# Moving the statistics of a LayerNorm from one convolution into the next projection

### What does this kernel compute?

```
def conformer_conv(u, b_glu, w_dw, b_dw, g_ln, b_ln):
    u = u + b_glu                     # u: projection output, 1024 columns
    a, gte = jnp.split(u, 2, axis=-1)
    h = a * jax.nn.sigmoid(gte)
    h = lax.conv_general_dilated(h, w_dw, ..., feature_group_count=512) + b_dw   # 31 taps, causal
    h = layer_norm(h, g_ln, b_ln)     # mean and variance over the 512 channels
    return jax.nn.swish(h)
```

### Which lines change?

The LayerNorm operations are split into two lists. The statistics (fp32 sums, squares, variance, square root, reciprocal) become nine groups, issued in the next chunk's projection, one at each of three places per ct: after the `a` matmuls, after the gate matmuls and after the halo matmuls. Their sums go to the PSUM banks PR[0] and PR[1] in place of two of PA, and the squares to `t2` in place of `t1`. The normalisation operations stay in the convolution, and one is issued after every second matmul. After the last chunk both lists follow one another, in the order as before.

```diff
--- before.py
+++ after.py
@@ -625,30 +625,52 @@
         OP("dve", "tensor_copy", out=w_dw_bf[:, :, 0:31], in_=w_dw, r=[c_vecs], w=[wdb_R])
         finish_wb()
         mh512 = mhalf1[:].to_broadcast([128, 512])
-        def ln_ops(c, col0):
+        def ln_stats_groups(c):
+            s_ap, s_R = PR[0][:], PR_R[0]
+            q_ap, q_R = PR[1][:], PR_R[1]
+
+            def mm_s(ct):
+                return lambda: OP("pe", "matmul", s_ap, lhsT=onesf[:], rhs=yb[:, ct, :], start=(ct == 0), stop=(ct == 3),
+                                  r=[y_R[ct], c_onesf], w=[s_R])
+
+            def sq(ct):
+                return lambda: OP("act", "activation", out=t2, in_=yb[:, ct, :], func=AF.Square, r=[y_R[ct]], w=[t2_R])
+
+            def mm_q(ct):
+                return lambda: OP("pe", "matmul", q_ap, lhsT=onesf[:], rhs=t2, start=(ct == 0), stop=(ct == 3), r=[t2_R, c_onesf], w=[q_R])
+            g = []
+            g.append([mm_s(0), mm_s(1), mm_s(2), mm_s(3), sq(0)])
+            g.append([mm_q(0), sq(1)])
+            g.append([mm_q(1), sq(2)])
+            g.append([mm_q(2), sq(3)])
+            g.append([mm_q(3),
+                      lambda: OP("dve", "tensor_scalar", out=lnm, in0=s_ap, scalar1=1.0 / 512, scalar2=None, op0=ALU.mult, r=[s_R], w=[lnm_R]),
+                      lambda: OP("dve", "tensor_tensor", out=lnv, in0=lnm, in1=lnm, op=ALU.mult, r=[lnm_R], w=[lnv_R])])
+            g.append([lambda: OP("dve", "scalar_tensor_tensor", out=lnv, in0=q_ap, scalar=1.0 / 512, in1=lnv, op0=ALU.mult, op1=ALU.subtract,
+                                 r=[q_R, lnv_R], w=[lnv_R]),
+                      lambda: OP("dve", "tensor_scalar", out=lnv, in0=lnv, scalar1=1.0, scalar2=EPS, op0=ALU.mult, op1=ALU.add,
+                                 r=[lnv_R], w=[lnv_R])])
+            g.append([lambda: OP("act", "activation", out=lnv, in_=lnv, func=AF.Sqrt, r=[lnv_R], w=[lnv_R])])
+            g.append([])
+            g.append([lambda: OP("dve", "reciprocal", out=lnv, in_=lnv, r=[lnv_R], w=[lnv_R])])
+            return g
+
+        def ln_norm_ops(c, col0):
             ops = []
-            s_ap, s_R = next_pa()
-            q_ap, q_R = next_pa()
             A = ops.append
-            for ct in range(4):
-                A(lambda ct=ct: OP("pe", "matmul", s_ap, lhsT=onesf[:], rhs=yb[:, ct, :], start=(ct == 0), stop=(ct == 3),
-                                   r=[y_R[ct], c_onesf], w=[s_R]))
-            for ct in range(4):
-                A(lambda ct=ct: OP("act", "activation", out=t1, in_=yb[:, ct, :], func=AF.Square, r=[y_R[ct]], w=[t1_R]))
-                A(lambda ct=ct: OP("pe", "matmul", q_ap, lhsT=onesf[:], rhs=t1, start=(ct == 0), stop=(ct == 3), r=[t1_R, c_onesf], w=[q_R]))
-            A(lambda: OP("dve", "tensor_scalar", out=lnm, in0=s_ap, scalar1=1.0 / 512, scalar2=None, op0=ALU.mult, r=[s_R], w=[lnm_R]))
-            A(lambda: OP("dve", "tensor_tensor", out=lnv, in0=lnm, in1=lnm, op=ALU.mult, r=[lnm_R], w=[lnv_R]))
-            A(lambda: OP("dve", "scalar_tensor_tensor", out=lnv, in0=q_ap, scalar=1.0 / 512, in1=lnv, op0=ALU.mult, op1=ALU.subtract,
-                         r=[q_R, lnv_R], w=[lnv_R]))
-            A(lambda: OP("dve", "tensor_scalar", out=lnv, in0=lnv, scalar1=1.0, scalar2=EPS, op0=ALU.mult, op1=ALU.add, r=[lnv_R], w=[lnv_R]))
-            A(lambda: OP("act", "activation", out=lnv, in_=lnv, func=AF.Sqrt, r=[lnv_R], w=[lnv_R]))
-            A(lambda: OP("dve", "reciprocal", out=lnv, in_=lnv, r=[lnv_R], w=[lnv_R]))
             for ct in range(4):
                 A(lambda ct=ct: OP("dve", "tensor_tensor", out=t2, in0=yb[:, ct, :], in1=lnm, op=ALU.subtract, r=[y_R[ct], lnm_R], w=[t2_R]))
                 A(lambda: OP("dve", "tensor_tensor", out=t2, in0=t2, in1=lnv, op=ALU.mult, r=[t2_R, lnv_R], w=[t2_R]))
                 A(lambda ct=ct: OP("act", "activation", out=CVT[:, ct, col0:col0 + 512], in_=t2, func=AF.Silu, bias=b_ln[:, ct:ct + 1],
                                    scale=g_ln[:, ct:ct + 1], r=[t2_R, c_vecs], w=CV_R[4 * c:4 * c + 4]))
             return ops
+
+        pending_stats = []
+
+        def pop_stats():
+            if pending_stats:
+                for f in pending_stats.pop(0):
+                    f()
 
         pending_ln = []
         for c in range(4):
@@ -665,10 +687,12 @@
                     for k in range(8):
                         OP("pe", "matmul", dst_ap, lhsT=WB[:, k, cbase + 128 * ct: cbase + 128 * (ct + 1)], rhs=xnT[:, cb, k, 32:544],
                            start=(k == 0), stop=(k == 7), r=[W_R[k]] + xr_main, w=[dst_R])
+                    pop_stats()
                 for (off, cbase) in ((0, 0), (32, 512)):
                     for k in range(8):
                         OP("pe", "matmul", PH[:, off:off + 32], lhsT=WB[:, k, cbase + 128 * ct: cbase + 128 * (ct + 1)],
                            rhs=xnT[:, cb, k, 0:32], start=(k == 0), stop=(k == 7), r=[W_R[k], xnT_R[cb][4]], w=[PH_R])
+                pop_stats()
                 pipeB.tick(pendingB)
                 OP("act", "activation", out=t1, in_=g_ap, func=AF.Sigmoid, bias=b_g[:, ct:ct + 1], r=[g_R, c_vecs], w=[t1_R])
                 OP("dve", "scalar_tensor_tensor", out=hT[:, ct, 32:544], in0=a_ap, scalar=b_a[:, ct:ct + 1], in1=t1,
@@ -679,6 +703,8 @@
                 OP("dve", "tensor_scalar", out=hT[:, ct, 0:32], in0=hT[:, ct, 0:32], scalar1=halo_mask[:, c:c + 1], scalar2=None,
                    op0=ALU.mult, r=[hT_R[ct], c_vecs], w=[hT_R[ct]])
             pipeB.drain(pendingB)
+            while pending_stats:
+                pop_stats()
             for ct in range(4):
                 acc_ap, acc_R = PR[ct % 2][:], PR_R[ct % 2]
                 for hf, (k0, nk) in enumerate(((0, 16), (16, 15))):
@@ -689,14 +715,18 @@
                         k = k0 + kk
                         OP("pe", "matmul", acc_ap, lhsT=dg[:, hf, kk, :], rhs=hT[:, ct, 2 + k:514 + k], start=(k == 0), stop=(k == 30),
                            r=[dg_R[hf], hT_R[ct]], w=[acc_R])
-                        if pending_ln:
+                        if pending_ln and k % 2 == 1:
                             pending_ln.pop(0)()
                 for f in pending_ln:
                     f()
                 pending_ln = []
                 OP("act", "activation", out=yb[:, ct, :], in_=acc_ap, func=AF.Identity, bias=b_dw[:, ct:ct + 1],
                    r=[acc_R, c_vecs], w=[y_R[ct]])
-            pending_ln = ln_ops(c, col0)
+            pending_stats.extend(ln_stats_groups(c))
+            pending_ln = ln_norm_ops(c, col0)
+        tail = [f for grp in pending_stats for f in grp] + pending_ln
+        del pending_stats[:]
+        pending_ln = tail
         early = [p2_init_A] + prep_pieces(0, scA)
         while pending_ln or early:
             if pending_ln:
```

### What did one profiled run look like?

One profiled execution on the slowest core, in us unless ns is written; L12 is line 12 of the kernel. 1 busy time (PEld: TensorE's weight loads), 2 busy tenths in 40 slices (PEclk: granted clock), 3 DMA queues, 4 the chain that ended last, 5 costly groups with the idle time before them and its releaser, 6 DMA issues.

```text
span 1643.1 us, 21857 instructions; the slowest of 8 cores (1631.9 to 1643.1 us)
## 1 busy us (share of the span) xinstructions
PE 1351.2 (82%) x6912; PEld 612.2 (37%) x6912; DVE 806.3 (49%) x1340; ACT 684.0 (42%) x890; POOL 86.9 (5%) x182
## 2 busy tenths in 40 slices
PE   1889876959596617989888888878899999999996
PEld 0344333424242303534333333334444444444442
DVE  2677563544444545553252222214456665566568
ACT  3444553323212014646657777753522222222223
POOL 2111111101000010000000000001100000000002
PEclk9999987979797857979989999999999999999999
DMA  8232533100000010000000001008212221222104
GB/s 258 71 125 65 180 94 135 43 12 15 2 1 0 1 35 12 1 1 1 1 1 1 1 27 39 27 15 280 77 52 77 78 103 52 77 78 103 52 27 180
DMA packets 32208, 98.45 MB, mean 60 GB/s; under 512 B 3376, under 2 KB 4016, under 8 KB 32048
## 3 DMA queue, kind: packets, MB, share of 16 engines
q1 hardware_dynamic: 32096, 97.06, 18.0%
HBM read 88.66 MB, written 8.39 MB: 59 GB/s over the span
## 4 chain that ended last, share of the span: by engine, by line
PE 65%; DVE 12%; ACT 10%; issue 6%; DMA 4%; SPq 1%; POOL 1%; DVEq 0%; ACTq 0%; POOLq 0%
PE ps_PA L147 33%; PE ps_PR L147 26%; DVE sb_ARENA L147 10%; ACT sb_ARENA L147 8%; PE ps_PT L147 5%; DVE sb_R L147 2%; SPq L147 1%; DMA sb_ARENA<-x_loc 1%; DMA sb_ARENA<-w_m 1%; PE ps_PH L147 1%; DMA sb_R<-w_in 1%; ACT sb_CVT L147 1%; POOL sb_st L147 1%; ACT sb_R L147 0%; DVEq L142 0%
## 5 line engine op out<-in xcount | busy, mean ns | idle before, releaser
L147 ACT ACTIVATE sb_ARENA<-ps_PA 128x1024 bf16<-128x1024 f32 (+1 forms) x368 | 347.3, 967 | 208.9 <-PE ps_PA L147 208.0
L147 PE MATMUL ps_PA<-sb_R,sb_ARENA 80*128 80x512 bf16 (+1 forms) x896 | 274.6, 394 | 30.7 <-DVE sb_ARENA L147 30.7
L147 PE MATMUL ps_PR<-sb_ARENA,sb_R 128*128 128x512 bf16 x640 | 200.7, 396 | 38.4 <-ACT sb_ARENA L147 37.4
L147 PE MATMUL ps_PR<-sb_R,sb_ARENA 128*128 128x512 bf16 x1024 | 228.5, 381 | 1.5 <-ACT sb_ARENA L147 1.5
L147 PE MATMUL ps_PA<-sb_ARENA 128*128 128x512 bf16 x1024 | 227.2, 379 | 2.6 <-DVE sb_R L147 2.5
L147 DVE TENSOR_TENSOR sb_R<-ps_PA,sb_R 128x1024 f32<-128x1024 f32 x144 | 176.3, 1224 | 87.0 <-PE ps_PA L147 79.5
L147 DVE TENSOR_TENSOR sb_ARENA<-sb_ARENA 128x512 bf16<-128x512 f32 (+3 forms) x260 | 136.6, 527 | 151.6 <-ACT sb_ARENA L147 122.5
L147 ACT ACTIVATE sb_ARENA<-ps_PR 128x512 f32<-128x512 f32 x128 | 76.2, 597 | 305.1 <-PE ps_PR L147 304.2
L147 PE MATMUL ps_PR<-sb_ARENA 128*128 128x512 bf16 x496 | 129.2, 418 | 58.2 <-DVE sb_ARENA L147 58.2
L147 PE MATMUL ps_PA<-sb_ARENA,sb_R 128*128 128x512 bf16 x640 | 153.8, 391 | 16.0 <-ACT sb_R L147 15.1
L147 PEld LDWEIGHTS ps_PR<-sb_R,sb_ARENA 128*128 128x128 bf16 x1024 | 100.6, 98 | 124.1 <-issue 5.2
(11 more groups left out here) (76 smaller groups left out, 1062.4 us busy)
## 6 DMA issues: line engine op xcount, KB each, us to landing
sb_ARENA<-w_m SPq DMA_DIRECT2D x32, 1024.0 KB, 5.1
sb_ARENA<-x_loc SPq DMA_DIRECT2D x48, 512.0 KB, 5.3
sb_R<-x_loc SPq DMA_DIRECT2D x16, 512.0 KB, 14.8
y<-sb_R SPq DMA_DIRECT2D x16, 512.0 KB, 2.6
sb_R<-w_in SPq DMA_DIRECT2D x8, 768.0 KB, 8.7
sb_ARENA<-w_in SPq DMA_DIRECT2D x8, 512.0 KB, 6.7
sb_ARENA<-w_out SPq DMA_DIRECT2D x8, 512.0 KB, 3.7
sb_ARENA<-cosT SPq DMA_DIRECT2D x8, 256.0 KB, 4.5
```

Of the source, the lines that this page charges most:

```text
L147: ins = getattr(eng, name)(*a, **kw)
```

### How long did it take before?

| what | value |
|---|---|
| median time | 1644.92 us |
| the profiled execution's own time | 1644.68 us |
| its span on the slowest core | 1643.1 us |
| TensorE busy in the span | 1351.2 us (82%) |
| VectorE busy | 806.3 us (49%) |
| ScalarE busy | 684.0 us (42%) |

### What was predicted before the run?

It took TensorE's in-order queue, waiting in the convolutions' first quarters, as the limit. 3 x 18 = 54 us saved less 31 us gave 23 to 28 us: 1619 us, range 1606 to 1633.

### Faster or slower?

Change in run time: -1.9%.

The changed kernel takes 1617.31 us (median of 11 runs) against 1645.03 us (10 runs): 28 us or 1.7% less by the medians. The ratio by the means is 0.9808, with a 95% interval from 0.9772 to 0.9844; two runs of the kernel before at 1661.7 and 1662.7 us raise its mean. The forecast was 1619 us, from 1606 to 1633. In the profiled execution of one later run (the order within the convolution changed alone) two cores show a lower granted clock than the other six; its rows are taken from core 4.

A forecast was written before the change was run, and what follows sets the result against it.

The forecast's parts named there:

- The saving in the convolution: First quarter of the second, third and fourth convolutions: 17 to 19 us saved in each of three chunks, 3 x 18 = 54.
- a chain of 18 us: VectorE in that first quarter: two filter builds, three normalisation rounds, a table load, then 15 matmuls; some 18 us instead of 36.
- The price in the projection: Projection: fp32 matmuls 6.9 us, waits for squares, two table loads, reciprocal; 11 to 12 us in two chunks, 8 in the last.
- The reciprocal: Projection: on VectorE ahead of the last x tile's scaling, so its transposes, next in TensorE's queue, wait about 4 us.
- The sum: Whole kernel: 3 x 18 = 54 us saved in the convolutions, less 31 in the projections, gives 23 to 28 us.
- The table loads: Projection: two more table loads are added there; no separate size for them, counted within the 31 us.
- The strongest way to the other side: Projection: ScalarE's queue and the reciprocal stall every quarter; it grows by 18 us and a little more, time about 1648 us.
- The tail behind the last chunk: Work after the last chunk: it keeps its order; no saving or cost was put on it.

### Why the prediction came out right

The main cause of the 28 us: TensorE waits less for the filter builds, which queue on VectorE behind the LayerNorm of the chunk before. In each of three chunks the last of these waits ended 35 to 36 us after the convolution's first filter build before the change, and 12.3 us after it with the change; in exchange the projection in front grew by 11.4, 13.8 and 8.0 us. TensorE's idle time in the three chunks fell by 24.9 us in all, and its busy time by 4.8 us.

**The saving in the convolution.** The prediction put it at 17 to 19 us per chunk, 54 us in all: a chain of 18 us left in the first quarter instead of 36. Measured were 21.1, 21.0 and 20.8 us, 62.9 us in all. The chain was right and its size too: the first quarter fell from 35.8 to 17.5 us in the third chunk, and by 55.0 us in all three. What the prediction left without a price is the other three quarters of each convolution, which became 2.5 to 2.7 us shorter per chunk, 7.9 us in all. The rest of the third chunk's convolution before, then its first quarter and its rest with the change (length, busy time of TensorE, weight loads, VectorE, ScalarE and GpSimd, granted clock, DMA):

```profile
451.60:474.48 22.88, 22.85 (x94) 9.75 (x95) 10.86 (x5) 1.38 (x2) 0.00 (x0) 0.88 0.00 1
...
421.30:438.78 17.48, 10.29 (x32) 3.86 (x33) 12.05 (x12) 4.54 (x5) 0.00 (x0) 0.80 0.00 1
438.78:459.00 20.22, 20.22 (x95) 9.05 (x94) 11.06 (x5) 2.06 (x3) 0.00 (x0) 1.00 0.00 1
```

TensorE is busy throughout in both; before, this stretch followed a wait of 10.8 us and had a granted clock of 0.88, and with the change it follows matmuls without a wait and has 1.00.

**The price in the projection.** The prediction put it at 11 to 12 us in two chunks and 8 us in the last, 31 us; measured were 11.4, 13.8 and 8.0 us, 33.2 us. The sum is near, but partly by luck: the wait for the reciprocal was put too high and the lower clock was left out. Most of it is TensorE's own work: its busy time in the three projections grew by 26.3 us, of which eight fp32 matmuls of 0.86 us in each make 20.6 us, and a lower granted clock in two of them (0.95 and 0.91 instead of 1.00) most of the rest, as an estimate from these clocks and the lengths of the stretches. Idle time grew by 6.9 us. With three of the four plain sums left out the projections shrank by 5.9 of the 7.7 us that the matmuls cost, so the sums filled little idle time. An fp32 matmul of 512 columns takes 0.86 us against 0.215 us for one in bf16 at the full clock. The Trainium skill, "FP8 and Floating Point Precision", section "TensorE Precision Notes", says that true FP32 takes four passes through the array; this trace agrees.

**The reciprocal.** The prediction said that the transposes of the last x tile would wait about 4 us behind it in the second and third chunk. They waited 2.9 us in each, but the same transposes had waited 1.6 and 1.7 us before the change, and with the reciprocal left out they waited 1.6 and 1.4 us. So the reciprocal added 1.3 and 1.6 us of waiting: this term was put more than twice too high. With the reciprocal left out the three projections shrank by 1.3, 3.2 and 0.4 us; of the 3.2 us of the third chunk half is TensorE's busy time, at a granted clock of 0.95 instead of 0.91.

**The sum.** The terms as they stand give 54 less 31, so 23 us (20 to 26 us with 17 to 19 us per chunk), or about 1622 us. The prediction wrote 23 to 28 us, and its forecast of 1619 us takes 26 us, some 3 us more than its terms give; no term is named for that. That 1619 us lies closer to the measured 1617.3 us is luck; what the terms lacked were the 7.9 us of the later quarters, less the 2.2 us that the projections cost beyond their 31 us.

**The table loads.** The prediction named two more in the projection. They are there, but one of them stood in the convolution before, so that ScalarE has one more per chunk (893 instead of 890 instructions). One costs 1.3 us: the load starts as the instruction before it ends, takes 1.28 us, and the next instruction starts 1.29 us after the load did. The Trainium skill, "ScalarE: Activation LUTs", section "What ACT_TABLE_LOAD costs", adds a drain of about 1.38 us and comes to 2.66 us per switch; no such drain is seen here, and the measurement decides.

**What the prediction did not separate.** It took the move into the projection for one effect. The runs show two:

- Most of the gain needs no overlap with the projection. With the kernel before left as it was but for the order in the convolution (all statistics issued behind the first filter build, then the filter matmuls, with a normalisation operation after every second) the time was 1625.3 us, against 1644.9 us for the kernel before beside it. With the statistics in a block between projection and convolution it was 1627.0 us against 1646.6 us. Both give some 20 of the 28 us. Before, the first sum stood behind a filter matmul that waited for its build, more filter matmuls stood between the sums, and all four normalisation rounds stood ahead of the next quarter's build. In the reordered kernel the reciprocal started 13.3 us behind the first build instead of 19.7 us, and the last wait for a build ended 13.3 instead of 16.0 us behind the start of the reciprocal. It is this chain that counts, and not what TensorE does beside the normalisation: there it did nothing for 10 us.
- The overlap itself is worth the rest, 8 to 10 us: 1627.0 to 1617.3 us. From the start of a projection to the first build, the changed kernel is 3.6 and 1.2 us shorter than the one with the block in the two chunks whose projections also prepare the next chunk's x tiles, and 7.0 us in the last, which prepares none.

The wider spacing of the normalisation belongs to the first effect. Undone in the changed kernel it costs 7 to 8 us, which is one normalisation round of 2.56 us ahead of the second filter build in each of three chunks. Put alone into the kernel before it gained nothing: 1651.9 us against 1646.6 us.

**The strongest way to the other side** was a projection that stalls in every quarter and grows by more than the convolution gives. It did not come: few of the sums of squares waited for ScalarE, and those by 0.5 to 0.9 us each.

The tail behind the last chunk was left unchanged in the prediction, and it is: from the last filter matmul to the start of the last Silu it took 52.2 us before and 52.5 us after, on different cores.

### What carries over to other kernels?

Where the next work waits for a chain, issue the chain's own matmuls without independent ones in between, and put as little of the chain as possible ahead of the build that is waited for: here the mixture cost about 9 us in a chunk. Before moving a chain to another stage, try reordering it where it is; here that gave some 20 of the 28 us. A chain moved into a busy stage costs most of its matmul time there (5.9 of 7.7 us for the sums that were left out), so count that stage's idle time and its queues on the other engines first. Price what runs behind a long wait as well as the wait: here the matmuls behind it had a lower granted clock, and 2.5 to 2.7 us per chunk came back when the wait went.

### What did the runs show of the hardware?

One VectorE scaling of 128x1024 elements, 0.65 to 0.76 us elsewhere in the convolution group, took 2.89 us in the third chunk of the changed kernel, in the stretch in which GpSimd cleared a buffer (2.27 us); before the change the same pair stood at 2.09 and 3.23 us. The two coincide in each trace that was read for it, but no run took the clearing away, so the cause is not shown. Nor is it shown that the time suffered: the transposes behind it waited 2.94 us, and 2.91 us in the second chunk, where no scaling was slow.
